# Single convolution groups, a layer norm beside the gates, whole-row modulation products and a stepwise second norm in a hybrid decoder block

## The diff under test

The convolution's event, four groups of 32 matmuls at once, becomes four events `cvg`; in time unit 0 the short-conv unit (0, 2) stands between the second and third group, in the others they stand between the short-conv units. The layer norm of time unit j now runs from the short-conv unit (j, 3) into the next round, the last one's normalisation behind gate step 0. ScalarE writes the squared mean itself. The background products become 24 whole rows of 128x1024, one per gate step from step 2 on, from two buffers of 512 KB in the space of `x`, with all of silu(c) and the scratch in SBUF; the reload of `x` for time unit 0 follows the last of them. Squares of the second norm are single events behind each `wo` product into two sets of buffers, and every chunk of the norm goes through one VectorE product and one ScalarE activation.

```diff
-    o += [("conv", 0), ("xsh", 1)]
+    o += [("cvg", 0, 0), ("cvg", 1, 0)] + sc_events(0, 2) + [("cvg", 2, 0), ("cvg", 3, 0), ("xsh", 1)]
...
-    o += sc_events(0, 2) + sc_events(0, 3)
+    o += sc_events(0, 3)
+    p = []
     for j in range(1, 4):
-        o += [("conv", j)]
+        o += sc_events(j, 0, after_cv=p[2:3], after_sb=p[3:4]) + [("cvg", 0, j)]
+        o += sc_events(j, 1, after_cv=p[4:5], after_sb=p[5:6]) + [("cvg", 1, j), ("cvg", 2, j)]
+        o += sc_events(j, 2) + [("cvg", 3, j)]
+        p = ln_events(j)
         if j < 3:
             o += [("xsh", j + 1)]
...
-        for r in range(4):
-            o += sc_events(j, r, after_cv=p[2 * r:2 * r + 1], after_sb=p[2 * r + 1:2 * r + 2])
...
+        o += sc_events(j, 3, after_cv=p[0:1], after_sb=p[1:2])
...
 def gate_order():
-            o += [("ga", m, r), ("ya", m, r), ("gb", m, r), ("yb", m, r), ("bg",)]
-        if m < NR:
+            o += [("ga", m, r), ("ya", m, r), ("gb", m, r), ("yb", m, r)]
+            if step == 0:
+                o += ln_events(3)[2:] + [("bgc",)]
+            elif step >= 2 and step - 2 < NBG:
+                o += [("bg", step - 2)]
+            elif step - 2 == NBG:
+                o += [("bgfin",), ("xr", 0)]
+            step += 1
+        if 0 < m < NR:
             o += [("xr", m)]
...
 def norm2_order():
+    units = [(m, r) for r in (0, 1) for m in range(4)] + [(m, r) for r in (0, 1) for m in range(4, KD)]
+    units += [(m, r) for r in (2, 3) for m in range(KD)]
+    o, apps = [], []
+    for m, r in units:
+        o += [("wo", m, r), ("sq2", m, r)] + apps[:1]
+        apps = apps[1:]
+        if (m, r) in ((5, 1), (1, 2), (1, 3)):
+            o += [("red2", r - 1)]
+            apps += [("app2", k, r - 1) for k in range(KD)]
+    for n, (j, r) in enumerate([(0, 0), (1, 0), (0, 1), (1, 1), (0, 2), (1, 2)]):
+        o += [("gu", j, r)]
+        if n == 0:
+            o += [("red2", 3)]
+            apps += [("app2", k, 3) for k in range(KD)]
+        o += apps[:3]
+        apps = apps[3:]
...
# ScalarE
+                        act.wait_ge(s_rstd, r)
                     act.activation(out=mean_sb, in_=bank[6], func=AF.Identity).then_inc(s_mean, 1)
+                    act.activation(out=var_sb, in_=bank[6], func=AF.Square).then_inc(s_msq, 1)
...
                     act.wait_ge(s_gate, 4 * n - 3)
                     if n > 1:
                         act.wait_ge(s_gy, n - 1)
-                    else:
-                        act.wait_ge(s_s, 16)
...
# VectorE
-                            product(bank[7][:, 0:256], ring_g[c % 3], cact_h[:, q * 256:(q + 1) * 256], modq[:, idx:idx + 1]).then_inc(s_bg, 1)
+                    product(scratch_g, ring_g[c % 2], cact_g, modq[:, c:c + 1]).then_inc(s_bg, 1)
...
-                    if k % 2 == 1:
-                        if 4 * r + k // 2 > 0:
-                            dve.wait_ge(s_h2d, 4 * r + k // 2)
-                        stt(tmpn[1], xk(k, r), gm[:, 8 + k:9 + k], rsn[r % 2], ALU.mult, ALU.mult).then_inc(s_t2, 1)
-                        dve.wait_ge(s_t2, 8 * r + k + 1)
-                        dve.tensor_scalar(out=hk(k, r), in0=tmpn[1], scalar1=mod[:, 24 + k:25 + k], scalar2=None,
-                                          op0=ALU.add).then_inc(s_h2d, 1)
-                    else:
-                        if 4 * r + k // 2 > 0:
-                            dve.wait_ge(s_h2a, 4 * r + k // 2)
-                        tt(tmpn[0], xk(k, r), rsn[r % 2], ALU.mult).then_inc(s_t2, 1)
+                    if n > 2:
+                        dve.wait_ge(s_h2a, n - 2)
+                    tt(tmpn[(n - 1) % 2], xk(k, r), rsn[r % 2], ALU.mult).then_inc(s_t2, 1)
...
# SyncE
-                if c >= 3:
-                    sp.wait_ge(s_bg, c - 2)
-                sp.dma_start(out=ring_g[c % 3], in_=wada_d[:, off:off + 256]).then_inc(d_rg[c % 3], 16)
+                if c >= 2:
+                    sp.wait_ge(s_bg, c - 1)
+                sp.dma_start(out=ring_g[c % 2], in_=wada_d[:, (16 + c) * 1024:(17 + c) * 1024]).then_inc(d_rg[c % 2], 16)
...
+                elif e[0] == "bgc":
+                    sp.wait_ge(d_xsh, 1024)
+                    sp.dma_start(out=cact_g, in_=cb_d).then_inc(d_ch, 16)
+                    load_bg(0)
+                    load_bg(1)
                 elif e[0] == "bg":
+                    if e[1] + 2 < NBG:
+                        load_bg(e[1] + 2)
```

More of the change, by code:

```diff
@@ L51, in mixer_order @@
         if j == 2:
[L52 to L55, removed]
-        for r in range(4):
-            o += sc_events(j, r, after_cv=p[2 * r:2 * r + 1], after_sb=p[2 * r + 1:2 * r + 2])
-            if j == 3 and r > 0:
-                o += [("bg",)]
+            o += [("load", "SWO"), ("load", "CWO")]
+        o += sc_events(j, 3, after_cv=p[0:1], after_sb=p[1:2])
         if j == 2:
-            o += [("load", "CWO"), ("load", "A5")]
+            o += [("load", "A5")]
     o += [("load", "B6")]
@@ L66, in gate_order @@
 def gate_order():
-    o = []
+    o, step = [], 0
     for m in range(KD):
         for r in range(NR):
-            o += [("ga", m, r), ("ya", m, r), ("gb", m, r), ("yb", m, r), ("bg",)]
-        if m < NR:
+            o += [("ga", m, r), ("ya", m, r), ("gb", m, r), ("yb", m, r)]
[7 more added lines that the diff above has]
+        if 0 < m < NR:
             o += [("xr", m)]
@@ L74, in gate_order @@
             o += [("load", {1: "A7", 3: "B8", 5: "A9"}[m])]
-    return o + [("bg",)] * 8 + [("load", "B10"), ("load", "C11"), ("load", "D12")]
+    return o + [("load", "B10"), ("load", "C11"), ("load", "D12")]
 def norm2_order():
[L79 to L88, removed]
+    units = [(m, r) for r in (0, 1) for m in range(4)] + [(m, r) for r in (0, 1) for m in range(4, KD)]
[14 more added lines that the diff above has]
+        apps = apps[3:]
+    assert not apps
     return o
@@ L147 @@
         RING.append(_e)
-    elif _e[0] == "conv":
-        RING += [("cv", j, _e[1]) for j in range(4)]
+    elif _e[0] == "cvg":
+        RING.append(("cv",) + _e[1:])
     elif _e[0] == "gu":
@@ L165 @@
 LAST_DN = {(g, h): max(N_DN[("dn", g, m, r)] for m in range(4 * h, 4 * h + 4) for r in range(NR)) for g in range(4) for h in range(2)}
[L167 to L193, removed]
 def build_nc():
@@ L251, in build_nc @@
         rs1 = [f32ap(M + 101632 + i * 2048, TU) for i in range(2)]
-        sqn = [bfap(M + 86016 + i * 1024, TU) for i in range(8)]
+        sqn = [[bfap(M + o + i * 1024, TU) for i in range(8)] for o in (86016, 49280)]
         rsn = [f32ap(M + 94208 + i * 2048, TU) for i in range(2)]
@@ L259, in build_nc @@
         mixed = bfap(M + 16384, KD * S)
-        gsb = [f32ap(M + 57472 + i * 2048, TU) for i in range(2)]
+        gsb = [f32ap(M + o, TU) for o in (61568, 109824)]
         gy = [f32ap(M + 105728 + i * 2048, TU) for i in range(2)]
@@ L263, in build_nc @@
         sg = [f32ap(M + 81920 + i * 2048, TU) for i in range(2)]
-        cact_h = f32ap(M + 61568, 512)
-        ring_g = [f32ap(M + 63616, 256), f32ap(M + 109824, 256), f32ap(M + 110848, 256)]
-        modq = f32ap(M + 111872, 96)
+        cact_g = f32ap(0, 1024)
+        ring_g = [f32ap(4096 + i * 4096, 1024) for i in range(2)]
+        scratch_g = f32ap(12288, 1024)
+        modq = f32ap(M + 111872, NBG)
         cact_f = f32ap(M + 102400, 1024)
@@ L277, in build_nc @@
         d_slot = {k: sem("d_slot" + k) for k in SLOT_OFF}
-        d_rg = [sem("d_rg%d" % i) for i in range(3)]
+        d_rg = [sem("d_rg%d" % i) for i in range(2)]
         d_rf = [sem("d_rf%d" % i) for i in range(2)]
@@ L415, in tensor_program @@
                     group(free_bank(e), w8("EAB"[sl], blk, r)).then_inc(s_sc, 1)
[L416 to L428, removed]
+                elif e[0] == "cvg":
+                    j, r = e[1], e[2]
+                    if j == 0:
+                        pe.wait_ge(d_xsh, 256 * (r + 1))
+                        if r == 0:
+                            pe.wait_ge(s_stap, 1)
+                    b = free_bank(("cv", j, r))
+                    for m in range(8):
+                        for i in range(4):
+                            g = j * 4 + i
+                            mm = pe.matmul(b[32 * i:32 * i + 32, :], lhsT=stap[:, (g * 8 + m) * 32:(g * 8 + m + 1) * 32],
+                                           rhs=xsh[:, g * XW + 8 - m: g * XW + 8 - m + TU], start=(m == 0), stop=(m == 7))
+                    mm.then_inc(s_conv, 1)
                 elif e[0] == "lnstat":
@@ L476, in tensor_program @@
                         pe.wait_ge(s_ln2, r)
-                    pe.wait_ge(s_sq2, 8 * r + 8)
-                    group(bank[6], [(ones_d, sqn[k]) for k in range(KD)]).then_inc(s_st2, 1)
+                    pe.wait_ge(s_sq2, N_SQ[("sq2", KD - 1, r)])
+                    group(bank[6], [(ones_d, sqn[r % 2][k]) for k in range(KD)]).then_inc(s_st2, 1)
                 elif e[0] == "gu":
@@ L498, in tensor_program @@
                     pe.wait_ge(s_sq2, 8 * (4 + r) + 8)
```

(99 more changed lines are left out.)

55 lines of the change are left out of this document (22 added, 33 removed).

## The program it belongs to

```python
c_act = silu(c)                                    # (B, 1024)
mod = c_act @ w_ada + b_ada                        # 6 x 1024: sh1 sc1 gt1 sh2 sc2 gt2
h = rmsnorm(x, norm1_g) * (1 + sc1) + sh1          # (B, 2048, 1024)
conf_in, sc_in, gate_in = split(h @ w_in)          # 1024, 3*512, 2*1024
u_a, u_b = split(conf_in + b_glu)
u = dwconv31(u_a * sigmoid(u_b)) + conf_dw_b       # causal, depthwise, 512 channels
y_a = silu(layernorm(u)) @ conf_w_out + conf_b_out
g_b, g_c, v = split(sc_in)
y_b = (g_b * dwconv3(g_c * v)) @ sc_w_out
ga, gb = split(sigmoid(gate_in + b_gate))
x = x + gt1 * ((ga * y_a + gb * y_b) @ w_o)
h2 = rmsnorm(x, norm2_g) * (1 + sc2) + sh2
f_g, f_u = split(h2 @ w_gu)                        # 2816 each
x = x + gt2 * ((silu(f_g) * f_u) @ w_down)
out = rmsnorm(x, final_g)
```

## Where the time went without the edit

| what | value |
|---|---|
| time, median of 3 runs | 969.46 us |
| profiled execution, its own time | 969.29 us |
| its span on the slowest core (core 4) | 967.8 us |
| spans of the 8 cores | 955.6 to 967.8 us |
| busy: TensorE, VectorE, ScalarE, GpSimd | 92%, 51%, 30%, 4% |
| chain that ended last | TensorE 74%, DMA 8%, VectorE 7% |
| undisturbed stretch, 363 to 387 us | 111 matmuls, TensorE busy 23.90 us, granted clock 1.00 |
| stretch 290 to 314 us (gates) | 97 matmuls, clock 1.00 |
| stretch 314 to 338 us (gates) | 90 matmuls, clock 0.93 |
| shifted copies, issue to landing | 2.8 us each, 130 KB |
| reload of `x`, issue to landing | 10.7 us each, 2048 KB |

### Its profile

One profiled execution on the slowest core, in us unless ns is written; L12 is line 12 of the kernel. 1 busy time (PEld: TensorE's weight loads), 2 busy tenths in 40 slices (PEclk: granted clock), 3 DMA queues, 4 the chain that ended last, 5 costly groups with the idle time before them and its releaser, 6 DMA issues.

```text
span 967.8 us, 14166 instructions; the slowest of 8 cores (955.6 to 967.8 us)
## 1 busy us (share of the span) xinstructions
PE 886.0 (92%) x4335; PEld 398.0 (41%) x4416; DVE 490.8 (51%) x876; ACT 292.6 (30%) x437; POOL 37.3 (4%) x67
## 2 busy tenths in 40 slices
PE   1478899999898899999998999999999999999993
PEld 0133334444343344444443444444444444444441
DVE  2745726667765456755754232382224522235576
ACT  2444475646322322224562111101110011100252
POOL 0420000000000000000000000000000000000000
PEclk9689989999999999999999999999999999999997
DMA  8975369251456465263311433031122211110036
GB/s 267 285 176 140 87 130 176 55 129 34 110 168 181 146 196 125 83 120 72 71 28 44 110 73 67 13 77 33 34 44 45 44 33 33 33 34 1 1 120 228
DMA packets 39815, 93.04 MB, mean 96 GB/s; under 512 B 4416, under 2 KB 25152, under 8 KB 35392
## 3 DMA queue, kind: packets, MB, share of 16 engines
q1 hardware_dynamic: 34704, 60.57, 20.5%
q0 software_dynamic: 5040, 31.57, 18.5%
HBM read 106.78 MB, written 8.39 MB: 119 GB/s over the span
## 4 chain that ended last, share of the span: by engine, by line
PE 74%; DMA 8%; DVE 7%; issue 5%; ACT 4%; SPq 1%; POOL 1%; DVEq 1%; ACTq 0%; POOLq 0%
PE ps L341 73%; DMA arena<-wada 6%; DVE arena L678 3%; DVE arena L675 2%; PE ps L426 2%; DVE ps L681 1%; DMA arena<-w 1%; DMA arena<-cb 1%; SPq L1031 0%; ACT arena L643 0%; POOL arena L949 0%; POOL arena L952 0%; ACT L596 0%; ACT L547 0%; ACT L507 0%
## 5 line engine op out<-in xcount | busy, mean ns | idle before, releaser
L341 PE MATMUL ps<-arena 128*128 128x512 bf16 x3760 | 840.4, 384 | 62.4 <-DVE arena L678 18.4
L341 PEld LDWEIGHTS ps<-arena 128*128 128x128 bf16 x3840 | 377.6, 99 | 524.0 <-issue 82.5
L678 DVE TENSOR_TENSOR arena<-ps,arena 128x512 bf16<-128x512 f32 (+1 forms) x156 | 107.4, 690 | 256.6 <-PE ps L341 226.9
L675 DVE SCALAR_TENSOR_TENSOR arena<-ps,arena 128x512 f32<-128x512 f32 (+1 forms) x208 | 155.7, 750 | 106.2 <-PE ps L341 82.3
L666 ACT ACTIVATE arena<-ps 128x512 f32<-128x512 f32 x88 | 52.2, 596 | 293.6 <-PE ps L341 293.6
L678 DVE TENSOR_TENSOR arena<-arena 128x512 f32<-128x512 f32 (+3 forms) x130 | 87.8, 696 | 31.6 <-ACT arena L509 13.3
L675 DVE SCALAR_TENSOR_TENSOR arena<-arena 128x512 f32<-128x512 f32 (+1 forms) x85 | 61.5, 738 | 21.2 <-ACT arena L570 7.4
L681 DVE SCALAR_TENSOR_TENSOR ps<-arena 128x256 f32<-128x256 f32 (+1 forms) x112 | 52.5, 469 | 37.9 <-DMA arena<-wada 22.9
L643 ACT ACTIVATE arena<-arena 128x512 bf16<-128x512 f32 x64 | 35.6, 617 | 67.0 <-DVE arena L675 67.0
L619 ACT ACTIVATE arena<-ps,arena 128x512 f32<-128x512 f32 x32 | 22.0, 687 | 67.6 <-PE ps L341 42.5
L625 ACT ACTIVATE arena<-ps,arena 128x512 f32<-128x512 f32 x32 | 22.0, 687 | 48.8 <-PE ps L341 45.7
(11 more groups left out here) (44 smaller groups left out, 155.7 us busy)
## 6 DMA issues: line engine op xcount, KB each, us to landing
arena<-w POOLq DMA_DIRECT2D x22, 1024.0 KB, 9.0
arena<-wada SPq DMA_DIRECT2D x96, 128.0 KB, 2.6
arena<-arena SPq DMA_DIRECT2D x64, 130.0 KB, 2.8
arena<-xc SPq DMA_DIRECT2D x8, 1024.0 KB, 9.6
arena<-wada SPq DMA_DIRECT2D x16, 512.0 KB, 17.1
arena<-xc SPq DMA_DIRECT2D x4, 2048.0 KB, 10.7
outT<-arena SPq DMA_DIRECT2D x32, 256.0 KB, 2.5
arena<-wd POOLq DMA_DIRECT2D x8, 768.0 KB, 6.8
```

Of the source, the lines that this page charges most:

```text
L341: last = pe.matmul(out, lhsT=w, rhs=m, start=(i == 0), stop=(i == len(pairs) - 1))
L675: return dve.scalar_tensor_tensor(out=out, in0=in0, scalar=scalar, in1=in1, op0=op0, op1=op1)
L678: return dve.tensor_tensor(out=out, in0=in0, in1=in1, op=op)
```

## Expected

TensorE was taken to bound the kernel, so only idle time and slower clock could be won back. Terms 5 + 0 + 2 + 6 + 5 = 18 us, plus 1.5 us for smaller waits, gave 950 us, range 941 to 961.

## Timing with the edit

New time over old: 1.0102, so slower.

The changed kernel takes 979.52 us against 969.5 us, a ratio of 1.0102 (95% interval 1.0085 to 1.0119), so it is 9.9 us slower. Some executions of either kernel ran with one die at a lower clock and took over 1100 us; ratios leave those out. The span of the slowest core went from 967.8 to 977.0 us, and all eight cores lie between 971.5 and 977.0 us.

What follows compares the result with a forecast made beforehand.

Steps and rivals of the forecast that it cites:

- smaller waits: Across the kernel: 1.5 us given back, on top of the 18 us of the named terms.
- the price of the copies: Convolution: shifted copies take 10.31 us to issue plus 2.8 us to land, against about 12 us lead: 1 us wait, twice.
- the move of the last layer norm behind gate step 0: Start of the gates: the last layer norm beside step 0 removes about 2 us of waiting.
- Background products in the gates: Gates: whole rows, each asked for two steps (10 us) ahead, remove the 2.92 us wait and two shorter ones: 6 us.
- The first convolution: Mixers: three short-conv groups ahead of the 4.42 us wait give 5 us; conv groups set singly give about 2 us.
- The second norm: Norm 2: squares following each product remove the 3.74 us wait and the 5.6 us shortfall around it: 5 us back.
- The check that ScalarE's 1.4 us fit a 1.7 us product: Norm 2: with squares behind each product, ScalarE needs about 1.4 us per 1.7 us group, tight but enough.
- The rival named in the prediction: Gates: 512 KB rows landing after 17.1 us make the stage 205 us, some 1005 us total; slower by over 2%: 0.05.

## Afterwards

### Why the prediction was wrong

950 us was forecast, 18 us of waiting given back and 1.5 us for smaller waits; measured were 979.5 us, some 10 us more than before. Counted by stage, the mixers took 8.2 us more where 5 us less were forecast, the gates 4.3 us less where 8 us less were forecast, and the second norm with the feed-forward 4.1 us more where 5 us less were forecast: misses of 13.2, 3.7 and 9.1 us. The waits that the forecast named at the convolutions and in the middle of the gates did go. At the last convolution, the gates' start and the second norm longer ones came, because the forecast looked at waits that the change removes and hardly at what the new places of the work would meet. Two of the costs are about equal: without the late copies alone the kernel took 10.1 us less by the ratio and 7.6 us by the medians, without the waits at the end of the second norm alone 9.3 and 10.0 us. The copies stand first because the mixers missed by most.

**The main cause: late copies of the convolution's input.** The forecast worked out 13 us for issuing and landing the 16 shifted copies against a lead of some 12 us, and charged 1 us, twice. For the third time unit that is what happened, 0.90 us. For the last one TensorE waited 8.76 us (6.8 to 8.8 us on the eight cores), and the granted clock had fallen to 0.50, its lower level (1.2 GHz), when it went on: the next 32 matmuls took 3.61 us instead of 1.92 us. The lead was 12.0 us as forecast. The copies' issue had moved from 190.4 to 204.1 us, while GpSimd issued the 1 MB weight load for the gates at 208.1 us; in the kernel before it did so at 211.7 us, when the copies had been issued and landed. Side by side, the load's 144 packets took 33.2% of the DMA engines' time and the copies' 2304 packets 46.7%, and a copy took 9.5 us to land instead of 2.9 us. With nothing but that load held back until the copies had landed, the wait was 0.97 us and the kernel 10.1 us faster by its ratio (7.6 us by medians), level with the one before (ratio 0.9998, interval 0.9968 to 1.0028). The step that failed is the price of the copies, 13 us to issue and land them: it came from rows in which no such load ran beside them, and beside one they took 20.8 us.

The Trainium skill's page "DMA: Bandwidth & Descriptors" (section "Queues, rings and completion order") says that each DMA engine serves the queues it has work for in turn, a packet at a time. No view here shows the order in which packets were served. The sizes fit: 33.2% of the 21 us are 7.0 us, and the copies took 7.8 us longer than those of the third time unit.

**The gates' start.** The forecast took the move of the last layer norm behind gate step 0 as a gain of 2 us. It became a wait of 5.49 us in place of 1.82 + 1.37 us. This is the second step that failed, a chain that was not counted: ScalarE and VectorE have the whole layer norm to do between the sigmoids of two steps, as ScalarE's timeline of the changed kernel shows (L603 is the first sigmoid of a step, L596 the layer norm, L612 the silu of the conditioning vector):

```profile
256.19 0.69 ACT L603 ACTIVATE arena<-ps,arena 128x512 f32<-128x512 f32 x1
...
260.80 1.28 ACT L596 ACT_TABLE_LOAD   x1 [3.35 <-DVE arena L663]
262.10 1.52 ACT L596 ACTIVATE arena<-arena 128x512 bf16<-128x512 f32 x2
265.02 0.81 ACT L596 ACTIVATE arena<-arena 128x512 bf16<-128x512 f32 x1 [1.40 <-DVE arena L663]
266.49 0.81 ACT L596 ACTIVATE arena<-arena 128x512 bf16<-128x512 f32 x1 [0.65 <-DVE arena L663]
267.21 1.04 ACT L612 ACTIVATE arena<-arena 128x1024 f32<-128x1024 f32 x1
268.26 1.28 ACT L603 ACT_TABLE_LOAD   x1
269.56 0.69 ACT L603 ACTIVATE arena<-ps,arena 128x512 f32<-128x512 f32 x1
```

From one step's first sigmoid to the next 13.4 us pass, 5.4 of them waits for VectorE and 2.6 table loads, in which ScalarE changes between the functions of sigmoid and silu. TensorE, which has six banks to run ahead in, needs about 7.8 us for six products (three of 8 matmuls and three of 4, 36 x 0.215). With the whole mixer order put back, the layer norm between short-conv units ahead of the gates, 0.89 us of this wait was left; that is the gain of 2 us that the forecast looked for, and it came without the move. With the layer norm cut into two halves behind two steps (and the weight load held back), 4.67 us stayed against 5.03 us uncut, while each half brought its own two table loads and its own wait of 3.3 to 3.6 us for VectorE. What each of these costs TensorE was not measured.

The Trainium skill's page "ScalarE activation tables: per-element evaluation and per-set limits" (section "What a function is on this engine") puts two functions of different sets one table load of 1283 ns apart; the trace has 1.28 us for each, two around the layer norm's silu.

**Background products in the gates.** Whole rows asked for earlier, instead of quarter rows and a second half of the conditioning vector, were to give 6 us back, from the waits of 1.46, 1.17 and 2.92 us and the clock behind them. This term held: all three waits went. From 290 to 338 us the changed kernel ran 222 matmuls at clock 1.00 against 187; 35 x 0.215 is 7.5 us. In the whole stage 4.3 us are left of it and of the removed waits, since the layer norm's wait is paid out of the same stage. With mixers and end of norm in their old order the kernel took 962.57 us (ratio 0.9882, interval 0.9805 to 0.996), and from the first to the last sigmoid 159.5 us against 168.6 us; less the 2.3 us at the gates' start that are 6.8 us. Which of the rows' new size, their earlier request and the whole vector does it was not separated.

**The first convolution.** Nearly right: the wait of 4.42 us behind the first convolution unit went, with the slower clock (0.86) behind it, and so did the 1.10 us wait ahead of the second, for which the forecast had 5 us and about 1 us. The changed kernel gets from the first convolution product to the first of the second time unit in 42.2 us (112.88 to 155.06) against 41.2 us (111.48 to 152.69), with 24 more matmuls, 5.2 us, done on the way; that is 4.2 us gained, since three smaller waits came there, 1.16, 1.22 and 0.83 us.

**The second norm.** The forecast took 5 us back because the squares follow each product at once. This is the third step that failed, a path it left out: it overlooked that six feed-forward steps instead of ten now stand ahead of the first that needs the last time unit, and that 14 norm chunks are packed behind five of them. A step with three chunks takes 4.6 us in the loop silu, product, norm product, norm activation, against 3.45 us on TensorE, and waits of 1.19 and 6.42 us came in place of 3.74 us. With ten steps and two chunks behind each of seven, both waits were gone and the kernel 9.3 us faster (ratio 1.0006), although the last chunk ended later, 30.4 us after the feed-forward's first silu against 26.3 us. With the old order of this end, where the last statistics come three steps later, 4.57 us of waiting stayed. The check that ScalarE's 1.4 us fit a 1.7 us product was right for the output projection, where no wait showed, and was not made for the steps behind it.

The rival named in the prediction, rows of 512 KB landing only after 17.1 us and stretching the gates to 205 us, did not happen: from 290 to 338 us a row landed in 5.7 us (median), and the gates took 172.3 us. Only with the mixers in their old order did one core of the profiled executions stop for a late row: VectorE waited 8.16 us for it and TensorE 2.50 us.

### What to carry to other kernels

A transfer timed alone does not give its time beside another: when work is reordered, list what other queues issue in the new interval, and hold back the one that has time. Filling TensorE's gaps can move the waits to the next place where ScalarE and VectorE hand work to each other: for every block put between two of TensorE's steps, compare its whole chain, waits and table loads with it, to the products that the free banks allow. A loop through two engines that is slower than TensorE's step cost nothing here once ten steps covered it instead of six, so count the steps ahead of its first consumer.

### What was not expected of the hardware

One load of 144 packets made each of 16 small copies land more than three times as late, in 9.5 us instead of 2.9 us, and the whole set 20.8 us (204.12 to 224.93) instead of the 13.0 us of the third time unit (173.12 to 186.07). The three stretches of 24 us that hold the waits of 5 to 9 us show a lower granted clock (0.79, 0.93, 0.86); with the 8.76 us wait cut to 0.97 us the stretch from 218 to 242 us held 197 matmuls, convolution's short ones among them, at 1.00.
